# The first norm's factor applied behind the products, gates scaled by GpSimd, and four smaller moves in a two-layer block kernel

## The chip, the core and the metric

The kernel runs on one core of a Trainium2 chip. The metric is the time of one execution in microseconds (us), as the median of several runs. The engines are TensorE (PE, with its weight loads PEld), VectorE (DVE), ScalarE (ACT), GpSimd (POOL) and the queue engine SyncE (SP); they run side by side and wait for each other on semaphores. An ACT_TABLE_LOAD is the instruction by which ScalarE changes the set of functions it can compute.

## The reference, cut to what matters

The input x has 256 tokens of width 1024, all in float32. Two blocks follow each other; only the first is touched in its computation:

```python
hn = rms_norm(h, norm_mix_pre)            # h * rsqrt(mean(h*h) + eps) * weight
p = hn @ w_in
p_rw, p_ret, g_rw, g_ret = _split(p, IN_SIZES)   # 1792, 3072, 1024, 1024 columns
y_rw = rwkv7_mixer(p_rw, ...)             # token shift with mu, then low-rank products w2, a2, g2
y_ret = retention_mixer(p_ret, positions) # q, k, v and a silu gate; group norm per head
merged = sigmoid(g_rw) * (y_rw @ w_branch_rw) + sigmoid(g_ret) * (y_ret @ w_branch_ret)
h = h + rms_norm(merged @ w_out, norm_mix_post)
f = conv_ffn(rms_norm(h, norm_ffn_pre), ffn_w_up, ...)
h = h + rms_norm(f, norm_ffn_post)
```

The second block is an FFN, a gated spatial unit beside a Mamba-2 mixer (whose step sizes go through an exponential), another FFN, and a gate with a last norm. The factor of `rms_norm` is one number per token, so it commutes with a product over features.

## The kernel before

**Stream of weights.** All large weights come as units of 1 MB ([128, 2048] float32) through a ring of 4 slots. SP loads unit u when `unit_used` says that unit u-4 is done. ScalarE writes the high part of a unit (`w_hi`, L1410, a copy to fp32r), VectorE the low part (`w_lo = w_raw - w_hi`, L1850), and TensorE makes three products per tile: hi*hi, hi*lo, lo*hi (`unit_t`, `unit_b`, `unit_r`). Activations are split the same way into `x_hi` and `x_lo`. A unit is 48 matmuls of 256 columns or 24 of 512. Each engine runs a program in fixed order written out by hand; `ahead(u)` in a program splits all units up to u+2, and `behind(step)` does the evacuations and splits that fall due after a step.

**Start.** SP issues the two halves of x, the identity (`ident`), the small columns (`cols`), then unit 0, unit 1 and so on. ScalarE squares the halves of x with a sum (L1443), GpSimd turns the sums into factors (`rsqrt`, L486), VectorE scales x to `xn` (L1891), TensorE turns `xn` into features (L767), ScalarE and VectorE write `x_hi` (L1509) and `x_lo` (L1897). Matmuls that nobody reads stand ahead of and behind the turning (`keep_busy`, L724). VectorE itself copies `w_hi` of unit 0 (L1908). Then come the products of unit 0 (L823, L828) and of the units 1 to 6 (L612), whose results ScalarE copies to `psh` (L1527, L1530) and VectorE mixes with the token before (L1988, L1990) into `pm`.

**Mixers, woven with products.** `fill(step)` puts parts (quarters of a unit) of the 12 units `ret`, the 8 units `gates` and 2 units `branch_rw` between the small matmuls of the mixers, by the table `WEAVE`. In the low-rank step (L844) `low_rank(0, ...)` makes the decay from 64 rows of weights, `key_sums` (L859) follows, then one unit is filled in, then a second `low_rank(0, ...)` from the other 64 rows makes `a_s`, and `over_features` (L869) follows. ScalarE stands ahead of them with Sin, Tanh, Sigmoid (L1536, L1568, L1569), each with its table. The gates are read from the banks by ScalarE with Sigmoid (L1561). In the retention, VectorE computes `qd_f` (L2203) and `sco` (L2210), TensorE multiplies `sco` by the values (L1091), the results are normed (L2233, L2237) and turned (L1107).

**Borders.** At the four FFN borders `norm_pair` norms the two halves of the tokens one after the other; ScalarE writes 6 of the 8 blocks of `x_hi` of the first half (L1458), makes the squares of the second half, then the other 2. TensorE reads them in `first_pair` (L782).

**Second block.** After the six `xbc` units ScalarE makes the exponential of the step sums (L1751), then `y2_hi` (L1509), then SiLU of `xbc_f` (L1767); TensorE turns `xbc_f` (L1286) when both `gm_lo` and `xbc_silu` are complete.

## Time and profile before

| | |
|---|---|
| median of 3 runs | 1083.73 us (1083.68 to 1086.38) |
| the profiled execution's own time | 1086.38 us |
| its span, first to last instruction | 1084.6 us |
| mean granted TensorE clock | 0.994 |
| PE busy | 1062.0 us, 98% |
| DVE, ACT, POOL busy | 738.2, 512.5, 205.0 us |
| HBM read | 183.31 MB |

The profiled execution is the slowest of the three runs: it lies 2.65 us above their median. The other 1.8 us between its time and its span lie around the first and last instruction. In a row of the timeline the numbers are start, length of the (merged) group, engine, line, operation, tiles, shape and count; square brackets hold the idle time ahead of it and what ended it.

### The profile page before, as it was taken

To read this page: it belongs to the slowest core of one execution; us is meant where nothing else is said; L and a number is where in the kernel's file an instruction comes from. 1 tells how busy PE (TensorE), PEld (TensorE's weight loads), DVE (VectorE), ACT (ScalarE), POOL (GpSimd) and SP (SyncE) were. 2 spreads that over 40 slices of the span, in tenths; PEclk is the share of its full clock that TensorE was granted. 3 is DMA by queue.
4 is the path that set the end of the run, shared out by engine and by line. 5 is a ranking of instruction groups with operands and counts; after the bars stand their busy time and mean duration, and the time that the engine had idled before them with its cause. 6 is when DMAs were issued, how large, how long until landed. Compare 5 with 4: busy or idle time off the path is not lost.

```text
span 1084.6 us, 19178 instructions
## 1 busy us (share of the span) xinstructions
PE 1062.0 (98%) x7964; PEld 938.4 (87%) x7964; DVE 738.2 (68%) x905; ACT 512.5 (47%) x601; POOL 205.0 (19%) x161
## 2 busy tenths in 40 slices
PE   7999999999999999999999999999999999999996
PEld 7978888999899999888888888889878888888885
DVE  6869555578678788547767644688866677675465
ACT  5383333553465555346434334645654543443353
POOL 1001262000002211000332400150800123322001
PEclk9999999999999999999999999999999999999998
DMA  8533323446465555545555555744443566555551
GB/s 285 190 117 125 111 83 115 137 159 221 158 212 168 181 193 188 191 165 194 184 179 187 188 193 184 256 136 159 145 153 112 182 221 193 179 181 186 194 192 40
DMA packets 125445, 185.36 MB, mean 171 GB/s; under 512 B 3200, under 2 KB 96944, under 8 KB 125376
## 3 DMA queue, kind: packets, MB, share of 16 engines
q1 hardware_dynamic: 123264, 177.60, 49.0%
q0 software_dynamic: 1968, 6.65, 1.9%
q8 instruction: 52, 0.85, 0.3%
q14 instruction: 17, 0.14, 0.0%
q10 hardware_dynamic: 144, 0.13, 0.0%
HBM read 183.31 MB, written 1.05 MB: 170 GB/s over the span
## 4 chain that ended last, share of the span: by engine, by line
PE 64%; DVE 2%; ACT 2%; issue 0%; POOL 0%; POOLq 0%; DVEq 0%; ACTq 0%
PE bank L639 21%; PE bank L652 20%; PE bank L612 12%; PE bank L704 4%; PE bank L782 2%; PE bank L1378 1%; PE bank L1192 1%; DVE w_lo L1850 1%; PE bank L731 1%; PE bank L1358 1%; PE bank L1336 1%; ACT w_hi L1410 0%; PE bank L1251 0%; PE bank L1232 0%; DVE resid L2569 0%
## 5 line engine op out<-in xcount | busy, mean ns | idle before, releaser
L1850 DVE TENSOR_TENSOR w_lo<-w_raw,w_hi 128x2048 fp32r<-128x2048 f32 x167 | 396.4, 2383 | 187.1 <-ACT w_hi L1410 186.6
L1410 ACT ACTIVATE w_hi<-w_raw 128x2048 fp32r<-128x2048 f32 x166 | 316.3, 1915 | 148.6 <-DMA w_raw<-in_ffn_w_down 87.3
L612 PE MATMUL bank<-x_both,w_hi 128*128 128x256 f32 x1280 | 231.4, 283 | 0.6 <-DVE w_lo L1850 0.4
L639 PE MATMUL bank<-x_both,w_hi 128*128 128x512 f32 x640 | 218.5, 394 | 0.0
L612 PEld LDWEIGHTS bank<-x_both,w_hi 128*128 128x128 f32 x1280 | 196.9, 189 | 2.2 <-DVE w_lo L1850 0.9
L612 PE MATMUL bank<-x_both,w_lo 128*128 128x256 f32 x640 | 180.3, 282 | 0.0
L639 PE MATMUL bank<-x_both,w_lo 128*128 128x256 f32 x640 | 166.1, 280 | 0.0
L639 PEld LDWEIGHTS bank<-x_both,w_hi 128*128 128x128 f32 x640 | 114.8, 188 | 20.5
L652 PE MATMUL bank<-w_hi,x_both 128*128 128x512 f32 x384 | 130.8, 409 | 0.0
L639 PEld LDWEIGHTS bank<-x_both,w_lo 128*128 128x128 f32 x640 | 120.5, 188 | 6.8
L612 PEld LDWEIGHTS bank<-x_both,w_lo 128*128 128x128 f32 x640 | 121.0, 189 | 0.0
L543 POOL CAST h_hi<-hid 128x512 f32 (+1 forms) x33 | 58.5, 1773 | 274.5 <-DVE hid L2359 135.0
L652 PEld LDWEIGHTS bank<-w_hi,x_both 128*128 128x128 f32 x384 | 73.6, 192 | 18.5 <-DVE w_lo L1850 0.5
L652 PE MATMUL bank<-w_hi,h_hi 128*128 128x512 f32 x216 | 84.9, 393 | 0.0
L652 PE MATMUL bank<-w_hi,h_lo 128*128 128x512 f32 x216 | 84.5, 391 | 0.0
L652 PE MATMUL bank<-w_lo,h_hi 128*128 128x512 f32 x216 | 83.8, 388 | 0.0
L652 PE MATMUL bank<-w_lo,x_both 128*128 128x512 f32 x192 | 76.8, 400 | 0.0
L486 POOL TENSOR_TENSOR norm_s<-norm_s 128x1 f32<-128x1 f32 x18 | 10.4, 577 | 276.6 <-DVE norm_s L1879 157.7
L1707 ACT ACTIVATE gate<-gate 128x512 f32<-128x512 f32 x20 | 12.6, 632 | 104.3 <-DVE gate L2353 104.3
L652 PEld LDWEIGHTS bank<-w_hi,h_lo 128*128 128x128 f32 x216 | 40.4, 187 | 9.5
L652 PEld LDWEIGHTS bank<-w_lo,h_hi 128*128 128x128 f32 x216 | 40.5, 188 | 8.9
L652 PEld LDWEIGHTS bank<-w_hi,h_hi 128*128 128x128 f32 x216 | 40.6, 188 | 8.3
(461 smaller groups left out, 1539.1 us busy)
## 6 DMA issues: line engine op xcount, KB each, us to landing
w_raw<-in_w_in SPq DMA_DIRECT2D x45, 1024.0 KB, 5.0
w_raw<-in_ffn_w_up SPq DMA_DIRECT2D x44, 1024.0 KB, 5.1
w_raw<-in_ffn_w_down SPq DMA_DIRECT2D x33, 1024.0 KB, 4.9
w_raw<-in_ffn_w_gate SPq DMA_DIRECT2D x22, 1024.0 KB, 5.1
w_raw<-in_w_out SPq DMA_DIRECT2D x12, 1024.0 KB, 4.9
w_raw<-in_w_branch_ret SPq DMA_DIRECT2D x4, 1024.0 KB, 4.9
w_raw<-in_ple_w_gate SPq DMA_DIRECT2D x4, 1024.0 KB, 4.9
w_raw<-in_w_branch_rw SPq DMA_DIRECT2D x2, 1024.0 KB, 6.1
```

The lines of the kernel that those rows point to most:

```text
L543: pool.tensor_copy(h_hi[:, bass.ds(at(2 * j, it, 8), 2), :], hid[:, b, :].rearrange("p (i n) -> p i n", i=2)).then_inc(S(name + "_hhi"), 1)
L612: mm = pe.matmul(dst, w[:, w_slot, c0:c0 + P], x, start=(first and n == 0), stop=(last and n == 2))
L639: mm = pe.matmul(dst, w, x, start=(k == 0 and n == 0), stop=(k == KD - 1 and n == 1))
L652: mm = pe.matmul(pb[banks[m][c]][:, :], x[:, k0 + k, m * P:(m + 1) * P], w[:, u % RING, o:o + 512], start=(k0 + k == 0 and n == 0), stop=( ...
L704: mm = pe.matmul(pb[banks[m][c]][:, :], x[:, k_all, m * P:(m + 1) * P], w[:, (u + i) % RING, o:o + 512], start=False, stop=(i == 1 and k = ...
L731: tr = pe.transpose(pb[first_bank + 2 * m + k // 4][:, k % 4 * P:(k % 4 + 1) * P], xn[:, m, k * P:(k + 1) * P], ident)
L782: return pe.matmul(pb[4 + m][:, i * T:(i + 1) * T], x[:, k, m * P:(m + 1) * P], w[:, (u + i) % RING, k * T:(k + 1) * T], start=start, stop ...
L1192: return pe.matmul(pb[m][:, :], x[:, 4 * i + k, m * P:(m + 1) * P], w[:, (u + i) % RING, k * 512:(k + 1) * 512], start=start, stop=stop)
L1336: mm = pe.matmul(pb[2 + n % 2][:, i * 64:i * 64 + 64], att[n % 2][:, i, :], xd_rm[:, m, h * 64:h * 64 + 64], start=True, stop=True)
L1410: act.activation(w_hi[:, u % RING, :], w_raw[:, u % RING, :], ACT.Copy).then_inc(hi_split, 1)
L1707: act.activation(gate[:, j // 2 % 2, :], gate[:, j // 2 % 2, :], ACT.Silu).then_inc(S(name + "_gate"), 1)
L1850: dve.tensor_tensor(w_lo[:, u % RING, :], w_raw[:, u % RING, :], w_hi[:, u % RING, :], ALU.subtract).then_inc(lo_split, 1)
```

## The change

1. **First norm.** TensorE turns x itself (`turn_first`) as soon as it has landed; the products run on x times the weight, not on the normed x. The factors of the tokens are spread over the partitions by two small float32 matmuls into bank 5 and copied to `x_scale`. `to_scale` on VectorE multiplies each result of the 7 `rw` units by it on the way out of the bank; ScalarE makes `now * (1 - mu)` in two instructions (`rw_kept`), VectorE adds `before * mu`. The `ret` blocks take the factor as the scale of ScalarE's copy.
2. **Order of the first units.** `ident` and `cols` are issued on ScalarE's queue; unit 0 comes right behind x on SP in two halves; its `w_hi` is copied in two halves, its `w_lo` made half by VectorE, half by GpSimd, so that GpSimd issues its six small loads after that. Unit 1 starts with its `w_hi` products.
3. **Gates.** ScalarE copies the raw gates out of the banks; GpSimd multiplies them by `x_scale` (`scaled_gates`, 8 instructions of 128x512); ScalarE makes the sigmoids later, 4 ahead of `yret_hi` and 4 behind it.
4. **Low rank.** The two products with 64 rows each are issued in turn, on the two halves of the rows, into different banks.
5. **Borders 1 and 2** (of the first block's FFN and the next): VectorE writes blocks 6 and 7 of `x_hi` for the first half (`last_hi`).
6. **Exponential** of the step sums: moved from behind the six `xbc` units into the second of them.

```diff
-            ident, cols issued by SP ahead of unit 0
+            first_w = w_raw[:, 0, :].rearrange("p (k n) -> p k n", k=8)
+            sp.dma_start(first_w[:, 0:4, :], w_in_k[:, 0:4, 0:256]).then_inc(S("first_w"), 16)
+            sp.dma_start(first_w[:, 4:8, :], w_in_k[:, 4:8, 0:256]).then_inc(raw_landed[0], 16)
...
-            norm(0)
+            rsqrt(norm_s[:, 6:7], norm_s[:, 2:3], "norm_ms", 1, "norm_rt")
+            pool.wait_ge(S("first_hi"), 2)
+            pool.tensor_tensor(w_lo[:, 0, UNIT // 2:UNIT], w_raw[:, 0, UNIT // 2:UNIT], w_hi[:, 0, UNIT // 2:UNIT],
+                               ALU.subtract).then_inc(S("norm_xn"), 2)
+            rsqrt(norm_s[:, 7:8], norm_s[:, 3:4], "norm_ms", 2, "norm_rt")
...
+            def scaled_gates(js):
+                for j in js:
+                    pool.wait_ge(S("gates_ev"), j + 1)
+                    dst = (sig_rw if j < 4 else sig_ret)[:, 2 * (j % 4):2 * (j % 4) + 2, :]
+                    pool.tensor_tensor(dst, dst, x_scale[:, :].unsqueeze(1).to_broadcast([P, 2, T]),
+                                       ALU.mult).then_inc(S("gates_raw"), 1)
...
+            def turn_first():
+                keep_busy(BUSY[0][0], 4)
                 for m in range(NHALF):
+                    pe.wait_ge(S(f"x_landed{m}"), 16)
                     for k in range(KD):
                         tr = pe.transpose(pb[k // 2][:, k % 2 * T + m * P:k % 2 * T + (m + 1) * P],
-                                          xn[:, m, k * P:(k + 1) * P], ident)
+                                          resid[:, m, k * P:(k + 1) * P], ident)
...
+            for k in range(KD):
+                if k % 4 == 0:
+                    pe.wait_ge(S("first_hi"), k // 4 + 1)
+                pe.wait_ge(S("norm_hi"), k + 1)
+                for c in range(2):
+                    high_first(0, 4, c, k, x_hi, w_hi, start=(k == 0 and c == 0))
+                normed(0)(k)
+                for c in range(2):
+                    high_first(0, 4, c, k, x_lo, w_hi)
+            pe.wait_ge(S("norm_xn"), 4)
+            for k in range(KD):
+                if k == KD - 1:
+                    pe.wait_ge(S("norm_rt"), 2)
+                    for m in range(NHALF):
+                        pe.matmul(pb[5][:, m * P:(m + 1) * P], norm_s[:, 6 + m:7 + m].to_broadcast([P, P]), ident, ...)
+                for c in range(2):
+                    mm = high_first(0, 4, c, k, x_hi, w_lo, stop=(k == KD - 1 and c == 1))
...
-            low_rank(0, small_w[0:64, 0, :], act_w[0:64, 0, :])
+            for t in range(4):
+                for first_bank, rows_, right in ((0, slice(0, 64), act_w[0:64, 0, :]), (2, slice(64, P), pm[64:128, 12, :])):
+                    mm = pe.matmul(pb[first_bank + t // 2][:, t % 2 * T:t % 2 * T + T],
+                                   small_w[rows_, 0, t * P:(t + 1) * P], right, start=True, stop=True)
             key_sums()
             fill("low_rank")
-            low_rank(0, small_w[64:128, 0, :], pm[64:128, 12, :])
             over_features()
...
-                half_hi(n, name, 0, range(before, 8), 0)
+                if n == 4:
+                    half_hi(n, name, 0, range(before, 8), 0)
...
-                        act.activation(dst[...], bank(4 + j % 4, 2), ACT.Sigmoid).then_inc(S("gates_ev"), 1)
+                        act.activation(dst, bank(4 + j % 4, 2), ACT.Copy).then_inc(S("gates_ev"), 1)
...
+            for j in range(4):
+                sigmoids(j)
             for b in range(4):
                 act.wait_ge(S("ret_yt"), b + 1)
                 act.activation(yret_hi[:, 2 * b:2 * b + 2, :], bank(b, 2), ACT.Copy).then_inc(S("ret_yhi"), 1)
+            for j in range(4, 8):
+                sigmoids(j)
...
+                if j == 1:
+                    act.wait_ge(S("dt_csd"), 3)
+                    act.activation(dt_s[:, 9:11, :, :], dt_s[:, 7:9, :, :], ACT.Exp).then_inc(S("dt_ecs"), 1)
...
+            def to_scale(j):
+                dve.wait_ge(unit_used, FIRST["rw"] + j + 1)
+                dve.tensor_tensor(psh[:, j % 2, :, 1:T + 1], bank(j % 4 if j else 4, 2),
+                                  x_scale[:, :].unsqueeze(1).to_broadcast([P, 2, T]), ALU.mult).then_inc(S("rw_cp"), 1)
...
+            for j in range(7):
+                to_scale(j)
+                ahead(FIRST["rw"] + j)
+                shift_mix(j)
...
-                    dve.wait_ge(S("gates_ev"), 4)
+                    dve.wait_ge(S("gates_ev"), 12)
...
+                dve.wait_ge(S("gates_ev"), 16)
```

## Rows read from the trace of the kernel before

**Rows 1.** The page: busy time of each engine.

```profile
PE 1062.0 (98%) x7964; PEld 938.4 (87%) x7964; DVE 738.2 (68%) x905; ACT 512.5 (47%) x601; POOL 205.0 (19%) x161
```

**Rows 2.** Waits of PE: line, whom it waited for: us in total, times, longest.

```profile
PE bank L782 <- ACT x_both L1458: 1.8, 4, 0.7
PE bank L1286 <- ACT xbc_f L1767: 1.6, 1, 1.6
```

**Rows 3.** The chain that ended last: start, us, what.

```profile
338.10 91.74 PE bank L612 x768
```

**Rows 4.** Windows: engines' busy time, then PEclk (granted clock), DMA share, GB/s.

```profile
60.00:80.00 20.00, 20.00 (x112) 16.06 (x111) 13.46 (x17) 15.57 (x21) 0.00 (x0) 0.91 0.32 106
700.00:720.00 20.00, 20.00 (x102) 16.91 (x101) 17.05 (x18) 8.09 (x8) 11.08 (x4) 0.91 0.37 119
```

**Rows 5.** Timeline of the start, 5 to 20 us.

```profile
5.89 2.50 PE L724 MATMUL bank<-consts 128*128 128x128 f32 x10 [5.89 <-DMA consts<-in_consts]
9.98 3.02 ACT L1509 ACTIVATE x_both<-bank,cols 128x256 fp32r<-128x256 f32 x8 [3.00 <-PE bank L767]
10.14 1.34 DVE L1908 CAST w_hi<-w_raw 128x2048 fp32r<-128x2048 f32 x1 [1.07 <-DMA w_raw<-in_w_in]
11.40 3.21 DVE L1897 SCALAR_TENSOR_TENSOR x_both<-bank,cols,x_both 128x256 fp32r<-128x256 f32 x8
12.41 4.67 PE L823 MATMUL bank<-x_both,w_hi 128*128 128x256 f32 x32
19.07 0.51 PE L612 MATMUL bank<-x_both,w_hi 128*128 128x256 f32 x2
```

**Rows 6.** Timeline of the low-rank step, 54 to 75 us.

```profile
54.29 1.28 ACT L1536 ACT_TABLE_LOAD   x1
59.61 1.96 PE L844 MATMUL bank<-act_w,small_w 64*128 64x256 f32 x8 [0.42 <-ACT act_w L1569]
70.60 1.99 PE L844 MATMUL bank<-pm,small_w 64*128 64x256 f32 x8
72.52 1.97 PE L869 MATMUL bank<-consts,norm_s 128*64 128x128 f32 x32
```

**Rows 7.** Timeline of PE in the retention, 220 to 229 us.

```profile
220.34 1.16 PE L1069 MATMUL bank<-resid 64*128 64x128 f32 x16
226.63 2.02 PE L1091 MATMUL bank<-vr_rm,sco 128*128 128x128 f32 x16 [0.91 <-DVE sco L2210]
```

**Rows 8.** Timeline of VectorE, GpSimd and PE, 218 to 251 us.

```profile
218.89 3.59 DVE L1850 TENSOR_TENSOR w_lo<-w_raw,w_hi 128x2048 fp32r<-128x2048 f32 x1 [1.06 <-ACT w_hi L1410]
219.27 1.06 POOL L533 TENSOR_TENSOR kr_rm<-kr_rm,small 128x512 f32<-128x512 f32 x1
222.41 2.28 DVE L1850 TENSOR_TENSOR w_lo<-w_raw,w_hi 128x2048 fp32r<-128x2048 f32 x1
224.61 0.68 DVE L2203 TENSOR_TENSOR qd_f<-resid,decay 128x512 f32<-128x512 f32 x1
244.98 4.23 DVE L2237 SCALAR_TENSOR_TENSOR sg_rm<-bank,ret_s,sg_rm 128x128 f32<-128x128 f32 x16
249.95 1.91 PE L1107 MATMUL bank<-consts,sg_rm 128*128 128x128 f32 x16
```

**Rows 9.** Timeline of VectorE and GpSimd, 711 to 724 us.

```profile
711.25 7.71 DVE L1850 TENSOR_TENSOR w_lo<-w_raw,w_hi 128x2048 fp32r<-128x2048 f32 x2
716.75 4.47 POOL L571 TENSOR_TENSOR vg_rm<-vg_rm,row_ln_g 128x1024 f32<-128x1024 f32 x1
```

**Rows 10.** Timeline of the step behind the `xbc` units, 773 to 781 us.

```profile
773.87 3.22 DVE L1897 SCALAR_TENSOR_TENSOR y_lo<-bank,cols,y_hi 128x256 fp32r<-128x256 f32 x8
778.21 1.94 PE L1286 MATMUL bank<-consts,xbc_f 128*128 128x128 f32 x16 [1.55 <-ACT xbc_f L1767]
```

**Rows 11.** Timeline of VectorE at the first FFN border, 301 to 305 us.

```profile
301.07 1.42 DVE L2284 SCALAR_TENSOR_TENSOR resid<-xn,norm_s,resid 128x512 f32<-128x512 f32 x2
304.09 0.88 DVE L1891 TENSOR_SCALAR xn<-resid,norm_s 128x512 f32<-128x512 f32 x2 [0.40 <-POOL norm_s L486]
```

More of the change, by code:

```diff
@@ L815, in _ @@
             pe.wait_ge(S("ident_landed"), 16)
-            norm(0)
-            pe.wait_ge(S("first_hi"), 1)
-            for c in range(2):
-                for k in range(KD):
-                    normed(0)(k)
-                    for n, x in enumerate((x_hi, x_lo)):
-                        pe.matmul(pb[3 * c][:, c * T:(c + 1) * T], w_hi[:, 0, k * 256 + c * P:k * 256 + (c + 1) * P],
-                                  x[:, k, :], start=(k == 0 and n == 0), stop=False)
-            pe.wait_ge(lo_split, 1)
@@ L826, in _ @@
-            for c in range(2):
-                for k in range(KD):
-                    mm = pe.matmul(pb[3 * c][:, c * T:(c + 1) * T], w_lo[:, 0, k * 256 + c * P:k * 256 + (c + 1) * P],
-                                   x_hi[:, k, :], start=False, stop=(k == KD - 1))
+            turn_first()
+            for k in range(KD):
[7 more added lines that the diff above has]
+                    high_first(0, 4, c, k, x_lo, w_hi)
@@ L830, in _ @@
+            mm.then_inc(unit_used, 1)
+            pe.wait_ge(hi_split, 2)
+            for k in range(KD):
+                for c in range(2):
+                    for n, x in enumerate((x_hi, x_lo)):
+                        high_first(1, 1, c, k, x, w_hi, start=(k == 0 and c == 0 and n == 0))
+            pe.wait_ge(lo_split, 2)
+            for k in range(KD):
+                for c in range(2):
+                    mm = high_first(1, 1, c, k, x_hi, w_lo, stop=(k == KD - 1 and c == 1))
             mm.then_inc(unit_used, 1)
-            for j in range(1, 7):
-                if j >= 3:
-                    pe.wait_ge(S("rw_cp"), max(j - 3, 1))
+            for j in range(2, 7):
+                if j >= 5:
+                    pe.wait_ge(S("rw_cp"), j - 3)
@@ L1575, in _ @@
                                bias=col("w0", t)).then_inc(S("rw_sw"), 1)
+            act.wait_ge(S("rw_z"), 2)
+            for t in range(4):
+                act.activation(a_s[:, t, :], bank(2 + t // 2, 2)[:, t % 2, :], ACT.Sigmoid,
+                               bias=col("a0", t)).then_inc(S("rw_as"), 1)
             act.wait_ge(S("rw_norm"), 1)
@@ L1578, in _ @@
             behind("low_rank")
-            act.wait_ge(S("rw_z"), 2)
-            for t in range(4):
-                act.activation(a_s[:, t, :], bank(t // 2, 2)[:, t % 2, :], ACT.Sigmoid,
-                               bias=col("a0", t)).then_inc(S("rw_as"), 1)
             act.wait_ge(S("rw_css"), 2)
@@ L1647, in _, with sigmoids @@
             behind("stats")
+            def sigmoids(j):
+                act.wait_ge(S("gates_raw"), AGAIN["gates_raw"][1] + j + 1)
+                dst = (sig_rw if j < 4 else sig_ret)[:, 2 * (j % 4):2 * (j % 4) + 2, :]
+                act.activation(dst, dst, ACT.Sigmoid).then_inc(S("gates_ev"), 1)
+            for j in range(4):
+                sigmoids(j)
             for b in range(4):
@@ L1918, in norm_pair @@
                 out(1)
-                half_lo(n, name, 0, range(before), 0)
-                sum_squares(n, 1)
-                half_lo(n, name, 0, range(before, before and 4), 0)
-                scaled(n, 1)
-                half_lo(n, name, 0, range(before and 4, 8), 0)
+                if before:
+                    last_hi(n, name, (6, 7))
+                    half_lo(n, name, 0, range(1), 0)
+                    sum_squares(n, 1)
+                    half_lo(n, name, 0, range(1, 4), 0)
+                    scaled(n, 1)
+                    half_lo(n, name, 0, range(4, 8), 0)
+                else:
+                    sum_squares(n, 1)
+                    scaled(n, 1)
+                    half_lo(n, name, 0, range(8), 0)
                 half_lo(n, name, 1, range(8), 0)
```

143 lines of the change are left out of this document (86 added, 57 removed).

## The prediction

> **What bounds the kernel now.** I read the page's part 1 first: TensorE is busy for 1062.0 us, 98% [rows 1], and VectorE, ScalarE and GpSimd have room over the whole span. So an edit pays only in three ways: it takes matmuls away, it closes one of TensorE's few waits, or it changes the granted clock. The waits of TensorE [rows 2] are short: 1.8 us in 4 pieces at the FFN borders, 1.6 us at L1286. The chain shows TensorE's pace when nothing is late: 768 matmuls of 256 columns in 91.74 us [rows 3], 0.1195 us each, so a unit of 48 takes 5.73 us. The windows [rows 4] show a mean clock of 0.91 in two stretches of 20 us: 9% of 20 us is 1.8 us lost in each. Both belong to light stretches of TensorE (small products and a wait, near 60 us and 700 us). The clock has two levels, 2.4 and 1.2 GHz; everywhere else between warm-up and tail it was the upper. I then read the timeline at each place that the diff touches.
>
> **1. The start.** The last thing that is late there is the beginning of unit 2: unit 1 starts at 19.07 [rows 5], so unit 2 at 19.07 + 5.73 = 24.8. What set 19.07: the identity landed at 5.89, 5 dummy products took 2.5 us, VectorE's scaling stood between them and the turning, `x_hi` began at 9.98, the copy of `w_hi` ended at 11.48 because unit 0 landed at 10.14, `x_lo` began at 11.40, and the products, at 12.41, ran at the pace of `x_lo` (3.21 us for 8, 0.40 each) [rows 5].
> After: the identity is issued about 0.9 us earlier and on a queue of its own; I take it as landed at 3.4 to 4.5. Dummies to 5.9 or 7.0, 8 transposes of each half (x has landed by then: ScalarE squares it from 4.3) to about 8.2 or 9.2, and `x_hi` begins at 7.6 to 8.6 in place of 9.98. VectorE makes two blocks of `x_lo` (0.8), half of `w_hi` (0.67), two blocks, the other half, four blocks: 3.2 + 1.34 = 4.55 us from about 8.9, so to 13.5. TensorE starts at about 10.5 behind the first half of `w_hi` and is through with 32 products (3.8 us) at 14.3. Then it needs both halves of `w_lo`: GpSimd's, 128x1024, begins at 12.0. The nearest row for two inputs is 1.06 us for 512 columns [rows 8], so about 2 us, to 14.1; if VectorE's half (1.15 us) has to wait for it, 15.3. 16 products (1.9 us) and the two small float32 matmuls for the factors (about 0.5, by the quarter of the 2.02 us that 16 records of that size take [rows 7]) end unit 0 at 17.7; 48 products end unit 1 at 23.4. Gain 1.4 us, with 0.6 (identity at 4.5 or later, or GpSimd's half late) and 2.2 as ends. Unit 2's weights don't stand in the way: GpSimd's six loads move behind its half of `w_lo`, that is behind the units 1 to 3 in the queues.
>
> **2. Behind the seven `rw` units.** Per unit VectorE does as much as before (a 512-column multiply, 0.68 us, in place of a subtraction of the same size), and ScalarE two copies of 256 in place of one of 512; both fit beside 5.73 us. But the last unit's results are on a chain that sets TensorE's wait at L844. ScalarE's table load for Sin stood right behind its last copy, at 54.29 [rows 6], and from there ScalarE goes without a gap to 59.36 (Sin, Tanh, Sigmoid with their three tables), for which TensorE waits 0.42 us. Now VectorE's multiply (0.68 and a handover of 0.1) comes first, then two ScalarE copies (0.76, by 0.38 each from the 3.02 for 8 [rows 5]) in place of one of 0.6. ScalarE's chain starts 0.9 us later and nothing hides it: +0.9 us, bounds 0.6 and 1.3.
>
> **3. Low rank side by side.** The second group of L844 starts at 70.60 and the next one at 72.52 [rows 6]: 1.92 us leave the path. How much the joined group costs the trace shows by another pair of groups: 16 records with 64 rows, in turn on the two halves, start at 220.34 and the next group stands 1.09 us later, while 16 records of 128 rows with the same 128 columns take 2.02 [rows 7]. So halves overlap nearly fully. The joined 16 records take the 1.9 us of one group and up to 0.35 more; I take 0.15. Gain 1.75, ends 0 (no overlap) and 1.95. `a_s` comes a fill earlier than needed; VectorE's and ScalarE's chain there has TensorE's two units of fill as cover.
>
> **4. Gates.** ScalarE loses the Sigmoid tables of the woven stretch (1.28 us each [rows 6]), GpSimd gains 8 instructions of 128x512, 1.06 us each [rows 8]. No path has them directly: the sigmoids are wanted from 254 us on, and ScalarE is idle for over 6 us ahead of `yret_hi`; the 4 sigmoids behind it (2.5 us) push the splits of the `branch_ret` units, which have about 3.5 us before TensorE needs them. What they can cost is the port: the first `w_lo` at 218.89 took 3.59 us beside GpSimd's multiply of 219.27 instead of 2.28 [rows 8], and two in a row took 7.71 instead of 4.6 beside GpSimd's long ones, which took 4.47 themselves [rows 9]. So they take turns, and each instruction with two SBUF inputs can wait for one of the other engine. Five gates are ready when GpSimd comes to them near 219, right where VectorE makes two `w_lo`, `qd_f` (0.68) and `sco`, for which TensorE already waits (0.91 ahead of 226.63 [rows 7]). Against one or two waits of 1.06 stand 1.28 us that ScalarE, free of a table load at 207, gains for these splits. Between -0.9 (all gained, no wait) and +1.3 (two waits, nothing of the gain left) I take +0.5. The last gate falls beside `sg_rm`'s multiply at 242.65; VectorE is done with L2237 at 249.21 and TensorE comes at 249.95 [rows 8], so of one wait of 1.06 some 0.25 is left over. Together +0.75, ends -0.9 and +2.1.
> The Trainium skill, GPSIMD Engine Reference, Specifications, gives this contention as a property of the shared SBUF interface (VectorE with two SBUF inputs or in a two-port mode). It speaks against the edit. By it alone each of the 8 multiplies could cost a VectorE instruction its length; the sum would then be the second rival's. The trace agrees that the two take turns.
>
> **5. Borders.** TensorE waits 0.65 us at each of two borders for blocks 6 and 7, which ScalarE writes behind the squares. VectorE is free at 302.49 [rows 11] and writes them in 0.5, so the wait all but goes. But what is late next is the second half: the scaled x is set by ScalarE's squares and GpSimd's factor, at 304.09 [rows 11], and VectorE now comes to it 0.1 to 0.2 us later. TensorE would wait there instead. Gain 0.2 each, 0.4 in all, ends 0 and 1.3.
>
> **6. Exponential.** One table load (1.28) and 0.16 us leave ScalarE's chain to the SiLUs, for which TensorE waits 1.55 us at 778.21 [rows 10]. Next late is `y_lo`: VectorE ends it at 773.87 + 3.22 = 777.09, so TensorE starts near 777.2. Gain 1.0, ends 0.8 and 1.45. In its new place ScalarE has about 2.9 us idle per unit against 1.5 of work: free.
> The Trainium skill, ScalarE: Activation LUTs, What ACT_TABLE_LOAD costs, puts a switch at 1.28 us plus a drain of about 1.38. In this trace the function follows the load after 1.29 us, so there is no such drain to win; with it the SiLUs would still be held by `y_lo`.
>
> **Sum.** -1.4 + 0.9 - 1.75 + 0.75 - 0.4 - 1.0 = -2.9 us. Against the profiled execution's 1086.38 that gives 1083.5 with its two dips of the clock. The other two runs, 2.65 us shorter with the same instructions, must have had less of such loss, so the median is what a median after compares with: 1083.73 - 2.9 = 1080.8 us.
>
> **The rivals.**
> - *The clock.* The light stretch ahead of L844 gets longer by the 0.9 of step 2, while the joined group fills the array's rows. If the dip near 64 us, which fell in the profiled execution, now goes, a median gains up to 1.8 us: 1079; with the ports in step 4 free as well (-0.75 - 0.9) 1077.4. For it: the joined group is twice as dense. Against it: `key_sums`, as light as before, is still there. 0.3.
> - *The port and the longer chain decide.* Step 3 brings nothing (the row halves do not overlap with 256 columns), step 4 costs its 2.1 and step 2 its 1.3: -1.4 + 1.3 + 0 + 2.1 - 0.4 - 1.0 = +0.6, 1084.3. Against it stand the rows of 64-row products. 0.12.
> - *Slower.* The start: if ScalarE's queue delivers the identity or the columns late (`x_hi` needs both), unit 0 starts late and all follows one to one. Its issue is earlier than before, when it landed at 5.89 behind 1 MB of x; here x and it share the engines. It decides from 2.9 us late on, and is measurable from about 6 us late: 1087. Nothing in the rows speaks for such a delay. 0.06.
> - *Nothing moves but the exponential*: the start bound by the landing of unit 0 (10.14 before; gain 0 there), step 3 as forecast: -2.9 + 1.4 = -1.5, 1082.2. For it: the queues run at 300 to 400 GB/s from 2 us on, so nothing lands faster by order alone; against it: the halves are issued 1 us earlier and unit 0 is waited for in halves. 0.15.
> - The forecast itself, 1080.8 with 1079.5 to 1082: 0.37.
>
> **How the numbers follow.** A measurement of this kernel tells about 0.3% (3.25 us) from no change. The forecast lies at -0.27%, just inside. All of the first rival and somewhat less than half of the forecast's own spread lie beyond 3.25 us: 0.3 + 0.15 = 0.45 faster. Slower by over 3.25 us needs the late identity or a clock dip that comes in all runs (+1.8 on top of the second rival): 0.08. The rest, 0.47, is within. The range reaches from the first rival's low end, with a bit of its step bounds, to the second rival with one dip of the clock: 1076.5 to 1086.
>
> **What would show each step.** In the profile after: `x_hi` (ScalarE) from near 8 and unit 2's first product near 23.4 (step 1); the table load of Sin near 0.9 us later relative to the last `rw` product and a wait of about 1.3 ahead of L844's heir (step 2); 16 records in about 2 us there and no second group (step 3); `w_lo` and `qd_f` near 220 longer than 2.28 and 0.68, and the wait at L1091's heir above or below 0.91 (step 4); waits for `x_both` at the borders moved from the products to the turning (step 5); the wait at L1286's heir near 0.5 and put down to `y_lo` (step 6). The forecast is wrong if `w_raw` of unit 0 or the identity is what TensorE waits for past 11 us, if the joined group takes near 3.8 us, or if the clock falls at a place where it did not before.

## The result, and the profile after

The changed kernel takes 1090.56 us (median of 6 runs, 1090.14 to 1091.84), the kernel before, measured with it, 1084.97 us (1083.68 to 1087.38, 6 runs). The ratio is 1.0051, with a 95% interval of 1.0038 to 1.0065: slower by half a per cent, where the prediction said 1080.8 us, faster or no change, and at most 1086. The profiled execution has a span of 1088.9 us against 1084.6.

Where the time went can be read by comparing the start of the same group of TensorE's products in both traces. The numbers are microseconds against the kernel before; minus is earlier.

| before, at | what starts there | changed | late gates | shifted `k0` | three parts |
|---|---|---|---|---|---|
| 53.47 | fill behind the `rw` units | +0.65 | +0.27 | +0.18 | -0.24 |
| 74.42 | fill behind the low rank | -1.70 | -2.07 | -2.18 | -3.69 |
| 203.30 | `kr_rm` turned | -1.15 | -1.56 | -1.74 | -3.76 |
| 226.63 | first products of `sco` | +5.54 | -2.77 | -1.71 | -3.79 |
| 288.08 | last units of `mix_out` | +6.70 | -1.65 | -0.51 | -3.87 |
| 495.97 | second border | +5.94 | -2.64 | -1.13 | -4.78 |
| 778.21 | behind the SiLUs | +5.07 | -3.75 | -3.16 | -6.86 |

(The last three columns are experiments, below; `k0` is GpSimd's multiply of `kr_rm`, [rows 8]. Each column is one profiled execution, and every stretch at the lower clock ahead of a row moves it: the kernel before lost 1.5 us in that way between 63.31 and 70.60, which is part of every -1.70 to -3.69 in the second row.) The changed kernel was ahead until 203 us, as forecast, and lost 6.7 us between there and 226.63. The list of TensorE's waits in the changed kernel behind the start (engine, product, line, whom it waited for: us in total, times, longest) names the place:

```profile
PE bank L631 <- DVE w_lo L1912: 5.9, 2, 5.5
PE bank L913 <- ACT act_w L1619: 1.4, 1, 1.4
PE bank L723 <- DVE w_lo L1912: 1.3, 1, 1.3
PE bank L1328 <- DVE y_lo L1959: 0.6, 1, 0.6
PE bank L804 <- ACT x_both L1500: 0.5, 2, 0.3
```

In [rows 2] the longest was 1.6. The timeline of VectorE, GpSimd and TensorE there, that answers to [rows 7, 8]:

```profile
215.83 10.94 DVE L1912 TENSOR_TENSOR w_lo<-w_raw,w_hi 128x2048 fp32r<-128x2048 f32 x1 [1.07 <-ACT w_hi L1452]
216.19 1.06 POOL L551 TENSOR_TENSOR kr_rm<-kr_rm,small 128x512 f32<-128x512 f32 x1
217.20 4.98 POOL L543 TENSOR_TENSOR sig_rw<-sig_rw,x_scale 128x512 f32<-128x512 f32 x4
222.13 2.48 POOL L543 TENSOR_TENSOR sig_ret<-sig_ret,x_scale 128x512 f32<-128x512 f32 x2
228.89 0.68 DVE L2304 TENSOR_TENSOR qd_f<-resid,decay 128x512 f32<-128x512 f32 x1
226.91 0.77 PE L631 MATMUL bank<-x_both,w_hi 128*128 128x256 f32 x2 [5.54 <-DVE w_lo L1912]
232.17 1.99 PE L1133 MATMUL bank<-vr_rm,sco 128*128 128x128 f32 x16
```

The reader is to see three things. GpSimd's seven instructions, 216.19 to 224.61, have the lengths that they have in the run with late gates (1.06 for `k0`, 1.25 from one multiply to the next); not one of them waited. VectorE's `w_lo`, 2.28 us alone [rows 8], stands over the whole of them: 0.36 + 8.42 + 2.16 = 10.94. And TensorE, idle for 5.54 us, then ran its 24 products in 5.26 us (226.91 to 232.17), which without the multiplies took 2.96 (221.50 to 224.46). The windows of the changed kernel (columns as in [rows 4], and one stretch of the 24 products alone) say why:

```profile
60.00:80.00 20.00, 18.69 (x119) 15.49 (x120) 13.95 (x18) 17.43 (x22) 0.00 (x0) 1.00 0.35 107
220.00:240.00 20.00, 14.46 (x120) 13.89 (x117) 15.84 (x16) 4.54 (x5) 5.59 (x5) 0.83 0.21 65
226.91:232.17 5.26, 5.26 (x24) 5.26 (x25) 5.26 (x5) 0.00 (x0) 0.00 (x0) 0.50 0.02 3
700.00:720.00 20.00, 20.00 (x102) 17.23 (x101) 13.82 (x17) 8.52 (x6) 5.14 (x3) 0.91 0.51 183
```

The 24 products ran at 0.50, the lower level (1.2 GHz), from first to last, behind the idle stretch: 2.3 us more than the 2.96. The mean of 0.83 over 20 us stands for 3.4 us of clock, but TensorE did not lose all of it, since a part of the lower stretch lies in its idle time (from 225.00 to 226.90 the granted clock is 0.61 and TensorE has nothing to do). So the 6.7 us are two parts. The fill begins 6.6 us behind the start of the `kr_rm` products and not 1.2: 5.4 us. And from there to the products of `sco` it is 5.26 us and not 4.00: 1.3 us, the slower clock less the wait of 0.91 for `sco` ([rows 7]), which is gone. The window near 60 us is at 1.00, where it was 0.91 in [rows 4].

The start, and what step 4 took to be covered, in the timeline of the changed kernel:

```profile
5.07 2.50 PE L743 MATMUL bank<-consts 128*128 128x128 f32 x10 [5.07 <-DMA consts<-in_consts]
7.36 3.39 PE L784 MATMUL bank<-consts,resid 128*128 128x128 f32 x16
9.80 3.03 ACT L1552 ACTIVATE x_both<-bank,cols 128x256 fp32r<-128x256 f32 x8 [3.62 <-PE bank L784]
12.30 4.09 PE L792 MATMUL bank<-x_both,w_hi 128*128 128x256 f32 x32
17.34 1.93 PE L792 MATMUL bank<-x_both,w_lo 128*128 128x256 f32 x14 [0.95 <-DVE w_lo L2041]
258.20 2.21 ACT L1703 ACTIVATE sig_ret<-sig_ret 128x512 f32<-128x512 f32 x4
260.29 3.74 ACT L1452 ACTIVATE w_hi<-w_raw 128x2048 fp32r<-128x2048 f32 x2
```

`x_hi` (9.80) is hardly earlier than in [rows 5], and the four sigmoids (258.20) stand right ahead of ScalarE's two splits.

### The profile page after: what moved, and what is told of

Read it like the earlier page. It is cut to its first block, busy times and chain, and to the rows that moved or that the text cites. A ratio compares the mean times of both kernels' runs of the same rounds, so it can differ in the third digit from the quotient of the medians.

```text
span 1088.9 us, 19217 instructions
## 1 busy us (share of the span) xinstructions
PE 1061.3 (97%) x7968; PEld 940.3 (86%) x7968; DVE 744.1 (68%) x908; ACT 513.7 (47%) x607; POOL 224.4 (21%) x170
## 4 chain that ended last, share of the span: by engine, by line
PE 61%; DVE 6%; ACT 2%; issue 1%; POOL 0%; POOLq 0%; DVEq 0%; ACTq 0%
PE bank L658 20%; PE bank L671 20%; PE bank L631 9%; PE bank L723 4%; DVE w_lo L1912 2%; PE bank L804 2%; PE bank L1420 1%; DVE xbc_f L2574 1%; PE bank L750 1%; ACT w_hi L1452 1%; PE bank L1400 1%; PE bank L1378 1%; PE bank L1274 0%; PE bank L1234 0%; PE bank L1293 0%
## 5 line engine op out<-in xcount | busy, mean ns | idle before, releaser
L631 PE MATMUL bank<-x_both,w_hi 128*128 128x256 f32 x1248 | 227.5, 285 | 6.6 <-DVE w_lo L1912 5.9
L565 POOL TENSOR_TENSOR h_lo<-hid,h_hi 128x512 f32 (+1 forms) x33 | 51.4, 1556 | 4.7 <-POOL h_hi L562 3.9
```

The source lines that it names most:

```text
L565: pool.tensor_tensor(h_lo[:, bass.ds(at(2 * j, it, 8), 2), :], hid[:, b, :].rearrange("p (i n) -> p i n", i=2), h_hi[:, bass.ds(at(2 * j, ...
L631: mm = pe.matmul(dst, w[:, w_slot, c0:c0 + P], x, start=(first and n == 0), stop=(last and n == 2))
```

## The experiments

All ratios are against the kernel before, measured on the same chip in the same job, with 95% intervals. The jobs used different chips, and the median of the kernel before lay between 1084.43 and 1085.26 us in them, so runs of different jobs are compared by their ratios. What is read from a trace is read from one execution.

### What the gate multiplies cost, and whether it is their amount

**1. The multiplies left out.**

```diff
-                    pool.tensor_tensor(dst, dst, x_scale[:, :].unsqueeze(1).to_broadcast([P, 2, T]),
-                                       ALU.mult).then_inc(S("gates_raw"), 1)
+                    pool.sem_inc(S("gates_raw"), 1)
```

> The changed kernel with the 8 gate multiplies of GpSimd left out (GpSimd only signals; the gates are then not scaled by the first norm's factor). Theory (the run): the split near 216 us takes 2.3 to 3.3 us, no wait of 5.5 us and no fall of the clock near 225 us: 1083.5 to 1084.5. Rival (ScalarE's order): the loss comes from ScalarE's moved copies and sigmoids, and the multiplies only stand beside it: 1089 or more. What is left above the kernel before, if anything, is then the start and the four later sigmoids, which this run keeps (about +1.6 us), against the gains of the low-rank products, the borders and the exponential (about -3.4).

Measured: 1081.91 us, ratio 0.9971 (0.9962 to 0.9981). Without them the whole change is 8.7 us faster than with them (0.9971 against 1.0051). That is at least 1.6 us more than expected. The expectation had the lower clock gone already; what its sum did not have is that TensorE's wait of 0.91 us for `sco` is gone too: -0.92 at 203.30 becomes -2.17 at 226.63.

**2. The same work, begun later.**

```diff
+            pool.wait_ge(S("ret_sc"), 4)
             scaled_gates(range(8))
```

> The changed kernel, but GpSimd begins the gate multiplies only when VectorE has written the last of sco (about 231 us in such a run), as VectorE then works from PSUM until its next split. Theory (the run): all the work is done, the wait near 222 us and the fall of the clock are gone, 1083.5 to 1085. Rival (the amount): the port is taken all the same and the loss of 6 us only moves to the splits behind sco: 1089 to 1091.

Measured: 1082.27 us, 0.9975 (0.9964 to 0.9985), 1.2 us below the range. All eight multiplies are done, 228.31 to 240.76, and `w_lo` stands beside `k0` alone:

```profile
215.42 3.58 DVE L1913 TENSOR_TENSOR w_lo<-w_raw,w_hi 128x2048 fp32r<-128x2048 f32 x1 [1.07 <-ACT w_hi L1453]
```

So it is where they stand, not how much they are. The table shows also what step 4 had hoped for: -1.56 at 203.30 becomes -2.77 at 226.63, 1.2 us, which fit the table load that ScalarE lost ahead of these splits (the three parts alone, which keep it, gain nothing there: -3.76 and -3.79); and then 1.1 us lost again at `mix_out`.

**3. TensorE kept busy in the wait**, to price the clock by itself.

```diff
             mm.then_inc(S("ret_r"), 1)
+            keep_busy(36, 1)
             fill("sc0")
```

> The changed kernel with 36 dummy products of 128x128 by TensorE right before the long wait for w_lo near 222 us (about 4.5 us of its 5.5 us), so that TensorE is not idle in it. If 3.4 us of the 6.7 lost there come from the lower clock that followed the idle wait, the clock stays at its upper level and the time is 1087 to 1087.8 with the wait for w_lo ending at the same place. If the clock has nothing to do with that wait, or falls all the same, 1090 to 1091.5.

Measured: 1088.99 us, 1.0045 (1.0027 to 1.0064). The dummies took longer than I had sized them: 8.06 us, so that the fill began at 228.91, 2.0 us later than in the changed kernel, and yet the products of `sco` came at 231.85, 0.3 us earlier. The 24 products in between took 2.94 us, and the window is at 1.00 where it was 0.83:

```profile
220.85 8.30 PE L743 MATMUL bank<-consts 128*128 128x128 f32 x72
231.85 1.95 PE L1134 MATMUL bank<-vr_rm,sco 128*128 128x128 f32 x16
220.00:240.00 20.00, 20.00 (x188) 19.59 (x187) 15.46 (x16) 4.91 (x5) 5.50 (x5) 1.00 0.19 66
```

So part of the loss is the clock that fell behind the wait: 2.3 us (5.26 to 2.94 for the 24 products), and not the 3.4 that I had put down. The overrun of 2.0 us takes nearly all of it back, and the time does not tell this run from the changed kernel: 1.0045 and 1.0051, with intervals that overlap.

### What shuts VectorE out

**4. A gap behind each multiply.**

```diff
                                        ALU.mult).then_inc(S("gates_raw"), 1)
+                    pool.wait_ge(S("gates_raw"), AGAIN["gates_raw"][1] + j + 1)
```

> The changed kernel, but GpSimd waits for each of its 8 gate multiplies before it issues the next, so that there is a gap between them; the work is the same. Theory (the run): what cost 6.7 us near 222 us is that GpSimd's seven instructions stand back to back, so VectorE's split, which reads two operands from SBUF, comes in only behind the last. With a gap it comes in behind the first or second: the split near 216 us takes about 3.5 us and not 10.94, TensorE waits under 1.5 us there, its clock stays up, and the time is 1084 to 1085.5 (5 to 6.5 less than the changed kernel's 1090.6). Rival (the amount): the eight multiplies take the port for as long as they take, with or without gaps: the split stays at 10 us or more and the time at 1090 to 1092.

Measured: 1084.87 us, 0.9988 (0.9975 to 1.0001), in the range of the theory:

```profile
215.33 4.85 DVE L1913 TENSOR_TENSOR w_lo<-w_raw,w_hi 128x2048 fp32r<-128x2048 f32 x1 [1.05 <-ACT w_hi L1453]
220.10 3.37 DVE L1913 TENSOR_TENSOR w_lo<-w_raw,w_hi 128x2048 fp32r<-128x2048 f32 x1
226.27 2.28 DVE L1913 TENSOR_TENSOR w_lo<-w_raw,w_hi 128x2048 fp32r<-128x2048 f32 x1
226.35 3.33 POOL L543 TENSOR_TENSOR sig_ret<-sig_ret,x_scale 128x512 f32<-128x512 f32 x1
```

`w_lo` takes 4.85 us and not 3.5: it waits for `k0` and the first multiply, which have no gap between them, and gets in at the first gap. From there the engines alternate: 3.22 for the next multiply, 3.37 for the next `w_lo`. Two details of the expectation missed: TensorE still waited 2.59 us for `sco`, and its clock still fell there (0.91 in the window 220 to 240).

**5. One gap only**, behind the third gate (the same line under `if j == 2`).

> The changed kernel, with GpSimd waiting for its own multiply once, behind the third gate. Theory (VectorE gets in at the first gap and nowhere else): the w_lo near 216 takes 2.28 + 1.06 + 3 x 1.25 + 0.2 = 7.3 us in place of 10.94, but then GpSimd runs its next three back to back and the next w_lo takes 2.28 + 3 x 1.25 = 6.0, so that sco is as late as in the changed kernel: 1088.5 to 1090.6. Rival (one gap is enough and they take turns from there): the second w_lo takes 3.4 and the time is near that of the run with all gaps, 1085 to 1086.

Measured: 1087.66 us, 1.0031 (1.0017 to 1.0045), between the two ranges. Both theories hit half:

```profile
215.51 7.29 DVE L1914 TENSOR_TENSOR w_lo<-w_raw,w_hi 128x2048 fp32r<-128x2048 f32 x1 [1.06 <-ACT w_hi L1454]
222.72 3.38 DVE L1914 TENSOR_TENSOR w_lo<-w_raw,w_hi 128x2048 fp32r<-128x2048 f32 x1
```

The first `w_lo` takes 7.29, as the first said, but the second takes 3.38, as the rival said: behind the gap the engines alternate although GpSimd's last three stand back to back again. (The profiled execution took 1092.17 us, 4.5 over the median of runs from 1085.65 to 1092.32; the clock fell in it twice, to 0.83 in the windows 220 to 240 and 700 to 720.)

**6. A run of five in the kernel before**: `sig_rw` multiplied by ones.

```diff
+            link(pool.memset(pad[:, :], 1.0))
             pool.wait_ge(S("ret_tr"), 4)
...
+            for j in range(4):
+                dst = sig_rw[:, 2 * j:2 * j + 2, :]
+                pool.tensor_tensor(dst, dst, pad[:, :].unsqueeze(1).to_broadcast([P, 2, T]),
+                                   ALU.mult).then_inc(S("ret_kd"), 1)
```

> The kernel before, and in it four multiplications by GpSimd back to back behind its multiply of k0: sig_rw by a tile of ones, in place, each 128x512; nothing else of the change, and VectorE's product with sig_rw waits for them. Theory (the run): VectorE's w_lo that begins near 218.9 us comes in only behind all five, 2.28 + 1.06 + 4 x 1.25 = 8.3 us plus a handover, in place of 3.59; TensorE already waits there, so all of the 4.7 us is on its path: 1089 to 1090, or 1092 to 1093 if its clock falls after the wait. Rival (it took ScalarE's new order of copies and sigmoids as well): one more wait of 1.25 at most, 1084 to 1086.5.

Measured: 1088.15 us, 1.0032 (1.002 to 1.0043), outside both ranges, and my theory of the unbroken run fell:

```profile
220.55 2.29 DVE L1857 TENSOR_TENSOR w_lo<-w_raw,w_hi 128x2048 fp32r<-128x2048 f32 x1 [1.06 <-ACT w_hi L1417]
221.32 2.43 POOL L535 TENSOR_TENSOR kr_rm<-kr_rm,small 128x512 f32<-128x512 f32 x1
```

`w_lo` took 2.29, GpSimd's `k0` waited for it and took 2.43, and from there each engine waited for one instruction of the other. What was left as a difference: here `k0` had come 0.77 us behind `w_lo` and waited; in the changed kernel it came 0.36 us behind it and did not. Three of the next runs shift GpSimd by tenths of a microsecond, one shifts VectorE by 1.2.

**7. GpSimd's run 0.34 us later**, the changed kernel.

```diff
             pool.wait_ge(S("ret_tr"), 4)
+            link(pool.memset(trig[:, 0:4, :, :], 0.0))
```

> The changed kernel, with a small memset by GpSimd, waited for, ahead of k0, so that GpSimd's run begins about 0.4 us later, that is 0.75 to 0.8 us behind VectorE's w_lo and not 0.36. Theory (who comes first): VectorE has the port by then, w_lo takes 2.29, k0 waits for it (2.4 in place of 1.06), and both take turns from there: 1084 to 1086. Rival (the unbroken run): w_lo takes 10.9 or 11 us, 1090 to 1091.

Measured: 1083.67 us, 0.9988 (0.9977 to 0.9999). One memset of 0.34 us takes nearly 7 us away (0.9988 against 1.0051). The timeline:

```profile
215.29 2.29 DVE L1913 TENSOR_TENSOR w_lo<-w_raw,w_hi 128x2048 fp32r<-128x2048 f32 x1 [1.06 <-ACT w_hi L1453]
218.56 3.31 DVE L1913 TENSOR_TENSOR w_lo<-w_raw,w_hi 128x2048 fp32r<-128x2048 f32 x1 [0.97 <-ACT w_hi L1453]
221.79 1.78 DVE L2305 TENSOR_TENSOR qd_f<-resid,decay 128x512 f32<-128x512 f32 x1
215.63 0.34 POOL L550 MEMSET trig<- 128x256 f32 x1
216.06 2.43 POOL L552 TENSOR_TENSOR kr_rm<-kr_rm,small 128x512 f32<-128x512 f32 x1
218.46 7.48 POOL L543 TENSOR_TENSOR sig_rw<-sig_rw,x_scale 128x512 f32<-128x512 f32 x4
```

`k0` begins at 216.06, 0.77 us behind `w_lo`, waits (2.43 in place of 1.06), and the four multiplies take 7.48 in place of 4.98: turns.

**8. VectorE later**, so that `w_lo` asks in the middle of the run.

```diff
+            dve.wait_ge(S("ret_kd"), 1)
             behind("yt")
```

> The changed kernel, but VectorE begins the w_lo of 215.8 us only when GpSimd's k0 is done, so about 1.5 us later, in the middle of GpSimd's run, which stays unbroken. Theory (who comes first: an instruction of VectorE that began a few tenths of a microsecond ahead of GpSimd's first, and had not got the port, is shut out till GpSimd pauses; one that asks while GpSimd is at work gets in behind that one instruction): this w_lo takes 3.4 us, the two engines take turns from there, and though it begins later the time is 1084.5 to 1086.5. Rival (the unbroken run shuts VectorE out as long as GpSimd has not had to wait itself): it ends near 226.7 as in the changed kernel, 1089.5 to 1091.

Measured: 1091.37 us, 1.0052 (1.0036 to 1.0069), 0.4 us above the rival's range. My theory (who comes first) fell here, the rival's mechanism held:

```profile
215.93 1.06 POOL L551 TENSOR_TENSOR kr_rm<-kr_rm,small 128x512 f32<-128x512 f32 x1
216.94 4.99 POOL L543 TENSOR_TENSOR sig_rw<-sig_rw,x_scale 128x512 f32<-128x512 f32 x4
217.02 11.69 DVE L1912 TENSOR_TENSOR w_lo<-w_raw,w_hi 128x2048 fp32r<-128x2048 f32 x2 [2.52 <-POOL kr_rm L551]
221.87 2.48 POOL L543 TENSOR_TENSOR sig_ret<-sig_ret,x_scale 128x512 f32<-128x512 f32 x2
```

The first of the two `w_lo` (9.49 of the 11.69) asked at 217.02 and got in at the end of the run, 224.3.

**9 and 10. The run of five in the kernel before, started earlier**: first the memset made long before, then the DMA issue of `row_mix` moved behind the run as well.

> The kernel before with the same four multiplications behind k0 as in the earlier run, but the memset of the ones made long before, so that k0 begins 0.4 us earlier, 0.38 us behind w_lo as in the kernel before. Theory (who comes first): now that w_lo is shut out behind all five, 2.28 + 1.06 + 4 x 1.25 + 0.2 = 8.5 us, if the gates are there by then; 1089 to 1092. Rival (in this kernel nothing shuts VectorE out, since ScalarE's order differs): they take turns, 3.4 us, and the time is 1086 to 1088 as in the earlier run.

> The kernel before with the four added multiplications, and GpSimd's DMA issue for row_mix moved behind them, so that k0 starts about 0.55 us earlier, within 0.2 us of w_lo's start. Theory (a run that has the port without waiting keeps it): k0 takes 1.06, the four multiplies 1.25 to 1.3 each, and w_lo about 8.5 us in place of 3.59, or 6 if it asks when k0 is done; TensorE's products of sco come 4 to 5 us later than in the kernel before, and the time is 1089 to 1091, up to 1094 with a fall of the clock. Rival (something else in the changed kernel shuts VectorE out): w_lo takes 3.6 at most and they take turns, 1086 to 1088.

Measured: the first 1089.71 us, 1.0049 (1.0032 to 1.0066); the second 1089.93 us, 1.0055 (1.0033 to 1.0077). The first missed its aim: `k0` still came 0.65 us behind `w_lo`, waited (2.54), and they took turns. Its time lies in the range of the theory all the same, for another reason, so the time does not decide here; the trace does. In the second it came 0.11 us behind:

```profile
217.66 10.45 DVE L1857 TENSOR_TENSOR w_lo<-w_raw,w_hi 128x2048 fp32r<-128x2048 f32 x2 [1.06 <-ACT w_hi L1417]
217.77 1.06 POOL L534 TENSOR_TENSOR kr_rm<-kr_rm,small 128x512 f32<-128x512 f32 x1
218.78 4.98 POOL L539 TENSOR_TENSOR sig_rw<-sig_rw,pad 128x512 f32<-128x512 f32 x4
```

The first `w_lo` took 8.25 us (expected 8.5), with nothing of the change in the kernel. From 221.43 to 226.63, TensorE's start of the products of `sco` slipped by 4.8 us (-0.93 to +3.86). In the first run, with turns, it slipped by 1.1 us, behind a wait of 0.5 for `k0`. The totals are alike all the same, and the clock accounts for most of that: in the window 60 to 80 us, long before the multiplies, it is 0.83 in the first trace and 1.00 in the second, and at 74.42 the first is 1.8 us late already and the second 1.1 early. In the window 220 to 240 both have 0.91.

**What the rows say together.** Nine traces show such a run. Where GpSimd's first instruction had the port without waiting, VectorE's two-input instruction got in at the first pause and nowhere before: 3.58 us behind `k0` alone (in the runs without multiplies there), 4.85 behind two, 7.29 behind four, 8.25 behind five, 10.94 behind seven. Where GpSimd had had to wait once since its last pause, every instruction alternated, back to back or not. Which of the two it becomes at this place went with whether `k0` began up to 0.38 us or from 0.65 us on behind `w_lo`. The memset itself is not what brings the turns: in experiments 9 and 10 it stood long before `k0`, and one has turns, the other the shut-out. These tenths are no rule for other places: in experiment 4 a `w_lo` at 226.27 took its plain 2.28 us, although GpSimd's multiply began only 0.08 us behind it, and it was the multiply that waited (3.33). Why a wait of GpSimd's changes what follows, and what sets the border, no row tells.

The Trainium skill, SBUF — State Buffer, Who interferes with whom, says that a VectorE instruction with two SBUF inputs contends with a GpSimd instruction that reads SBUF. It calls the shared port pair an exclusive lock, and says of VectorE's modes with two ports that whoever issues first has the pair for the whole instruction, while the other fully blocks. Carried over to `w_lo`, this fits where GpSimd came 0.77 us behind and waited. In the changed kernel it does not fit: by the record VectorE was the first to start, by 0.36 us, and it was the one that blocked, and what it waited for was a run of seven instructions and not one.

### The other parts

**11. Low rank alone** (the two products in turn; their banks and waits as in the change).

> The kernel before with the low-rank products side by side alone. Theory: 1.75 us less, and the fall of the clock near 64 us goes with it since the two light groups become one denser: 1081.5 to 1083.3. Rival (the fall of the clock there went for another reason, step 2's longer wait): it stays in the records near 64 us, and the time is 1083.3; with no gain from the halves of the array at all, 1085.

Measured: 1083.21 us, 0.9985 (0.9974 to 0.9996). The fill at 74.42 starts 2.98 us earlier, though TensorE came 0.4 us later to the low-rank step: 1.9 from the second group, which is gone, and 1.5 from the clock, whose fall near 64 us is gone in this trace too (1.00 in the window 60 to 80; in the window 700 to 720 this trace has 0.83, where [rows 4] has 0.91). So the fall goes with the two separate groups, if not every time: of the four traces that have them, three show it (0.91, 0.83, 0.83) and one does not (1.00, experiment 10); of the 13 traces with the joined group none does.

**12. Three parts alone** (low rank, borders, exponential in the kernel before).

> The kernel before with three parts of the change alone: low-rank products side by side, two border blocks by VectorE, the exponential moved. If steps 3, 5 and 6 are what the prediction made of them (1.75 + 0.4 + 1.0), 3.15 us less than the kernel before: 1081.8, and with the fall of the clock near 64 us gone as in the changed kernel 1080.5. If these parts only moved waits in the changed kernel, 1084 to 1085.

Measured: 1080.43 us, 0.9965 (0.9954 to 0.9977). This is the lowest median of all, though experiment 14 in the same job has as low a ratio. In its profiled execution the clock does not fall at all between warm-up and tail, which is why its column in the table gains more than the median.

**13. Sigmoids moved** (late gates; the last four behind ScalarE's splits for `rest0` and `rest1`).

```diff
-            for j in range(4, 8):
-                sigmoids(j)
             behind("rest0")
             behind("rest1")
+            for j in range(4, 8):
+                sigmoids(j)
```

> The run with the late gate multiplies, and in it the last four sigmoids moved behind ScalarE's two splits for rest0 and rest1. Theory: from the second split behind yret_hi on, ScalarE and VectorE work in one loop per unit of branch_ret that is as long as TensorE's unit, so the 2.1 us that the four sigmoids put ahead of it are never made up, and TensorE waits for them at mix_out. Moved, they fall into ScalarE's idle time: 1.0 to 1.3 us less than the 1082.3 of the late multiplies, so 1081.0 to 1081.3, and the milestone of mix_out lies 2.5 us or more ahead of the kernel before. Rival (the wait at mix_out is the transfer of the weights, as the profile names it): nothing changes, 1082 to 1082.5.

Measured: 1081.67 us, 0.9972 (0.9961 to 0.9983). At 288.08 it stands at -2.24 where the late gates alone stood at -1.65: 0.6 us, half of what I expected, and 0.1 of it was there before the sigmoids; TensorE's wait at `mix_out` fell from 1.3 to 0.9 us and was 0.4 in the kernel before. The time alone (0.9972 against 0.9975) does not tell the two runs apart.

**14. The identity first on SP**, in the same kernel; **15.** the same in the three-part kernel.

> As the run with late multiplies and moved sigmoids, and with the identity issued first on SyncE's queue, ahead of x. Theory (the identity was late): it landed at 5.07 us and not at 3.4 to 4.5 as forecast, and TensorE can't begin before it; first in the queue it lands near 3, the turning starts 1.5 us earlier and unit 2 about as much: 1079.5 to 1080. Rival (the clock): TensorE's clock stays low through the turning, which then only runs at half clock for longer, or x itself lands later: 1080.8 to 1081.5, no gain.

> The kernel before with the three parts (low-rank products side by side, borders, exponential), and the identity issued first on SyncE's queue and the columns on ScalarE's. If the identity is what the start of the kernel before waits for, 0.5 to 1.5 us less than the 1080.4 of the three parts; if the start is bound by the landing of unit 0's weights (10.14 in the kernel before, and later by the 0.4 us of one more issue ahead), the same within 0.3 us or 0.2 more.

Measured: 1081.02 us, 0.9964 (0.995 to 0.9977), and 1081.74 us, 0.9969 (0.9957 to 0.9981). The first starts 0.85 us earlier (unit 2 at 24.21), though the identity landed 1.55 us earlier (3.35 against 4.90 in experiment 13). The rest went in the turning, which took 3.47 us in place of 2.72: its transposes stand 0.21 us apart until 8.4, and 0.11 only from there on, and TensorE waits 0.14 us for the second half of x. That is what the rival said. The second gained nothing (0.9969 against 0.9965):

```profile
3.30 2.50 PE L723 MATMUL bank<-consts 128*128 128x128 f32 x10 [3.30 <-DMA consts<-in_consts]
7.92 1.97 PE L766 MATMUL bank<-consts,xn 128*128 128x128 f32 x8 [2.12 <-DVE xn L1897]
10.75 1.97 PE L766 MATMUL bank<-consts,xn 128*128 128x128 f32 x8 [0.86 <-DVE xn L1897]
12.51 3.62 PE L723 MATMUL bank<-consts 128*128 128x128 f32 x16
```

The warm-up products end before the scaled x is there, TensorE is idle for 2.12 and 0.86 us, and its last 16 warm-up records take 3.62 us where they took 1.95 in the three-part kernel. That is nearly twice, the pace of the lower clock; the granted clock of the window, 1.00, does not show it, so this is read from the lengths alone. The first product comes at 15.78 against 12.17. But this execution is the slowest of its seven (1084.92 us, median 1081.74), so these 3.6 us are not what the earlier identity costs as a rule; the ratios put that near nothing.

## Why the prediction was wrong

The step that failed is **4, Gates**: +0.75 us forecast, with +2.1 as its end, and +7.9 measured (6.7 by the products of `sco`, 1.2 from there to `mix_out`). Inside it:

- *"So they take turns"* was the error. It rested on [rows 9], where GpSimd's own instruction had grown to 4.47: a row from a run in which GpSimd had waited. [rows 8] held the other case: `k0` at 1.06, not grown, beside a `w_lo` of 3.59. One row of one GpSimd instruction fits both readings. With the five gates that I knew to be ready behind `k0`, and the 1.25 us each that came out later, reading it as "VectorE waits until GpSimd pauses" gives 2.28 + 1.06 + 5 x 1.25 + 0.3 = 9.9 us for `w_lo` and a loss of over 5 us; I bounded the cost by two waits, not by the run. (The rival *port and longer chain* had the same bound.)
- The multiplies take 1.25 us each, not 1.06, and six of them stood in the run, not five.
- The sentence on the Trainium skill in this step says that the trace agrees that the two take turns. The traces with the change show turns in some runs and a shut-out in others.
- No step had the clock fall behind a long wait; it added 2.3 us to the 5.54 us of idle time.
- The splits behind the 4 later sigmoids were to have "about 3.5 us before TensorE needs them", so the sigmoids were put at nothing. TensorE waited 1.3 us at `mix_out` in place of 0.4, of which experiment 13 took back about half.
- The gain that I counted against the waits was real: 1.2 us with the late gates, where I had 1.28.

**1, The start**: forecast -1.4, measured +0.65 at 53.47, outside its ends. Two terms failed. The identity landed at 5.07 us, not at 3.4 to 4.5, and the turning took 3.39 us where the forecast had some 2.3, as its transposes stand 0.21 us apart until 10.3 and 0.11 only from there on. So `x_hi` began at 9.80 and not at 7.6 to 8.6. Everything behind it kept its distances (0.95 us of wait for the halves of `w_lo` included), and unit 2 came at 25.53, not at 23.4. The identity was issued at 0.74 in place of 1.64 and landed 0.82 us earlier, no sooner behind its issue than before; issued ahead of x it landed at 3.35. The +0.65 is one execution: the nine traces with this start and the identity on ScalarE's queue lie between +0.04 and +0.85, the six with the start of before between -0.24 and +0.52. So the new start gained nothing, and it is not what made the kernel slower.

**2, Behind the `rw` units**: forecast +0.9; the wait grew from 0.42 to 1.42. Right.

**3, Low rank**: forecast -1.75; -3.43 from 63.31 to 74.42, of which 1.5 is the clock (the 24 products of the fill took 5.78 us in place of 7.29) and 1.9 the second group. Right in size, and the rival *The clock* was right about that dip; what it gained was far less than what step 4 lost.

**5, Borders**: forecast -0.4; -0.29 and -0.47. TensorE waits 0.3 at most for `x_both` there. Right in mechanism, nearly twice the gain.

**6, Exponential**: forecast -1.0; -0.90, with 0.6 left for `y_lo`. Right.

The sum of steps 2, 3, 5 and 6 is -2.25 and came out near it: -2.5 without the clock. The rival *Slower* had the right sign for a wrong reason: it had the identity as what comes late, and the time was lost 200 us behind it. The range was missed because the cost of step 4 was bounded at two waits.

What stays open: the distance of late gates, sigmoids and identity all mended (1081.02) to the three parts alone (1080.43) is within what these runs tell apart (0.9964 and 0.9965). So the moved norm with its gates brings no gain that was measured here, even where its stall is gone.

## What to carry to other kernels

Don't price a shared port by one wait: look in the trace whether the neighbour's instruction was lengthened or not. In these traces, where it was not, the other engine's instruction waited for the whole unbroken run. What took most or all of the loss away here was a pause in the run (0.9988 with a gap behind each multiply), a start where VectorE already held the port (0.9988), and best a start where VectorE works from PSUM (0.9975). Price the idle time of TensorE with its clock on top: 2.3 us behind 5.5.

## What the hardware showed that was not expected

- A shift of about 0.4 us in one engine's start moved the time from 1.0051 of the kernel before to 0.9988.
- An identity that landed 1.55 us earlier brought the first product forward by 0.88 us only (10.98 against 11.86), since the turning then ran for longer at the slower pace.
- With one denser group of 64-row products, a fall of the clock that two lighter ones had in three of four traces was in none of 13 (window 60 to 80 us at 1.00).
